# Waits for earlier landings between the issues of the first transfers

### Which function is being tuned?

```python
xn = rms_norm(x, norm_mix_g[l])
z = jnp.einsum("bsd,dc->bsc", xn, w_in[l])        # 1024 x 3072: B, C, h, q, k, v
y_conv = short_gated_conv(gb, gc, hh, conv_w[l], conv_b[l])
y_attn = chunk_band_attention(q, k, v, q_norm_g[l], k_norm_g[l], rel_bias[l])
x = x + jnp.einsum("bsc,cd->bsd", y_mix, w_out[l])
xn = rms_norm(x, norm_mlp_g[l])
hid = jnp.square(jax.nn.relu(jnp.einsum("bsd,df->bsf", xn, w_mlp_in[l])))
x = x + jnp.einsum("bsf,fd->bsd", hid, w_mlp_out[l])
```

### Which lines change?

SyncE's program in the head gets ten waits. Each stands in front of an issue or a run of issues and holds SyncE until a transfer that it issued some places earlier has landed: the eight pieces of the first weights have a semaphore each (`first_in`), and so has each x unit (`xT_in`). The order of the issues, their sizes and the other engines' programs stay.

```diff
+            def weights_landed(n):
+                sp.wait_ge(first_in[n], 16)
+
+            def x_landed(n):
+                sp.wait_ge(xT_in[n], 16)
+
             x_unit(0)
             first_weights(0, 1, 2)
             x_unit(1)
             first_weights(3)
+            weights_landed(0)
             x_unit(2)
-            first_weights(4, 5)
+            weights_landed(1)
+            first_weights(4)
+            weights_landed(2)
+            first_weights(5)
+            x_landed(1)
             x_unit(3)
-            first_weights(6, 7)
+            weights_landed(3)
+            first_weights(6)
+            x_landed(2)
+            first_weights(7)
+            weights_landed(4)
             x_unit(4)
+            weights_landed(5)
             x_rows(OWN)
+            x_landed(3)
             x_rows(1)
+            weights_landed(7)
             x_unit(5)
             x_rows(2)
             x_unit(6)
```

### What did one profiled run look like?

One profiled execution on the slowest core, in us unless ns is written; L12 is line 12 of the kernel. 1 busy time (PEld: TensorE's weight loads), 2 busy tenths in 40 slices (PEclk: granted clock), 3 DMA queues, 4 the chain that ended last, 5 costly groups with the idle time before them and its releaser, 6 DMA issues.

```text
span 226.9 us, 2749 instructions; the slowest of 8 cores (225.5 to 226.9 us)
## 1 busy us (share of the span) xinstructions
PE 218.1 (96%) x1064; PEld 176.0 (78%) x1064; DVE 174.2 (77%) x183; ACT 140.5 (62%) x152; POOL 28.8 (13%) x19
## 2 busy tenths in 40 slices
PE   8798999999999998999999999999999999999993
PEld 8366888767788877888988787888888888888882
DVE  2587677889899824656775799989999999998832
ACT  2564977556981525665435498498878787878600
POOL 1214500000083850002500000000000000000000
PEclk9889999999999999999999999999999999999999
DMA  5999999999997995338788599999999999998002
GB/s 114 286 343 319 334 332 344 331 339 284 313 278 205 271 277 161 116 109 207 230 232 302 211 263 321 321 347 326 344 344 331 339 341 342 348 329 329 7 0 92
DMA packets 11743, 60.48 MB, mean 267 GB/s; under 512 B 1491, under 2 KB 1747, under 8 KB 5714
## 3 DMA queue, kind: packets, MB, share of 16 engines
q1 hardware_dynamic: 11586, 60.30, 83.5%
q10 hardware_dynamic: 144, 0.01, 0.1%
HBM read 59.26 MB, written 0.52 MB: 263 GB/s over the span
## 4 chain that ended last, share of the span: by engine, by line
PE 73%; DVE 13%; DMA 4%; POOL 4%; ACT 2%; issue 1%; SPq 1%; DVEq 0%; POOLq 0%; ACTq 0%
PE ps L912 20%; PE ps L914 20%; PE ps L913 20%; DVE wlo L651 6%; PE ps L1026 4%; POOL t L391 4%; DMA xraw<-x_first 3%; PE ps L1017 2%; PE ps L1005 2%; DVE xlo L642 2%; PE ps L1113 2%; PE ps L936 1%; DVE wlo L646 1%; DMA us<-ext 1%; PE ps L918 1%; PE ps L917 1%
## 5 line engine op out<-in xcount | busy, mean ns | idle before, releaser
L651 DVE TENSOR_TENSOR wlo<-raw,whi 128x2048 fp32r<-128x2048 f32 x36 | 83.0, 2319 | 9.7 <-ACT whi L430 9.2
L430 ACT ACTIVATE whi<-raw 128x2048 fp32r<-128x2048 f32 (+1 forms) x45 | 75.3, 1683 | 12.4 <-PE ps L914 9.6
L912 PE MATMUL ps<-whi,xhi 128*128 128x512 f32 x112 | 45.9, 410 | 3.0 <-DVE wlo L646 1.8
L913 PE MATMUL ps<-whi,xlo 128*128 128x512 f32 x112 | 44.3, 395 | 0.0
L914 PE MATMUL ps<-wlo,xhi 128*128 128x512 f32 x112 | 44.2, 395 | 0.0
L912 PEld LDWEIGHTS ps<-whi,xhi 128*128 128x128 f32 x112 | 21.2, 190 | 11.1 <-issue 2.8
L912 PE MATMUL ps<-whi,hT 128*128 128x512 f32 x64 | 25.3, 395 | 0.4 <-DVE hT L859 0.4
L912 PE MATMUL ps<-whi,hidT 128*128 128x512 f32 x64 | 25.6, 400 | 0.0
L914 PEld LDWEIGHTS ps<-wlo,xhi 128*128 128x128 f32 x112 | 21.4, 191 | 4.7
L913 PE MATMUL ps<-whi,hidT 128*128 128x512 f32 x64 | 24.9, 390 | 0.0
L913 PE MATMUL ps<-whi,hT 128*128 128x512 f32 x64 | 24.9, 389 | 0.0
(11 more groups left out here) (116 smaller groups left out, 295.1 us busy)
## 6 DMA issues: line engine op xcount, KB each, us to landing
raw<-w_all SPq DMA_DIRECT2D x37, 1024.0 KB, 12.3
raw_more<-w_all SPq DMA_DIRECT2D x9, 1024.0 KB, 12.4
bias<-bias SPq DMA_DIRECT2D x8, 320.0 KB, 4.2
raw<-w_first SPq DMA_DIRECT2D x8, 256.0 KB, 7.3
xback<-xtok SPq DMA_DIRECT2D x4, 512.0 KB, 15.6
xraw<-xT SPq DMA_DIRECT2D x3, 512.0 KB, 13.1
xraw<-x_first SPq DMA_DIRECT2D x4, 256.0 KB, 7.2
cprm<-convp SPq DMA_DIRECT2D x1, 1024.0 KB, 10.5
```

The costliest lines, as they stand in the source:

```text
L430: return act.activation(o, i, ACT.Copy, **kw)
L651: vec.tensor_tensor(low_of(g), raw_of(g), whi[:, g % NHI].bitcast(F32), ALU.subtract).then_inc(s["lo_v"], 1)
L912: mm(o, lhs(0, j), hi_, start=start and j == 0, stop=False)
L913: mm(o, lhs(1, j), hi_, start=False, stop=False)
```

### What were the times without the change?

| | before |
|---|---|
| median of 3 runs | 228.65 us (228.39 to 229.12) |
| the profiled execution's time | 228.72 us |
| its span, slowest core | 226.9 us (cores 225.5 to 226.9) |
| TensorE busy | 218.1 us, 96% |
| VectorE, ScalarE busy | 174.2 us, 77%; 140.5 us, 62% |
| DMA moved | 60.48 MB, mean 267 GB/s |
| pieces of the first weights, issue to landing | 7.3 us (median of 8) |
| first x units, issue to landing | 7.2 us (median of 4) |
| first 50 us: idle of GpSimd before its gains, for x units 1 and 3 | 11.5 us in 2 waits |
| first issue of a 1 MB group of weights | 12.20 us |

### What did the forecast say?

TensorE was taken to bound the kernel after the head; an earlier x tile and a shorter low part, 0.7 + 0.8 = 1.5 us at best, capped at about 1.4, were taken as 1.1 us: 227.5 us, range 226.3 to 229.3 us.

### Did it help?

The edit cost 1.0% of the run time.

With the waits the kernel takes 230.76 us (median of 20 runs, 228.91 to 232.7) against 228.19 us (median of 20 runs, 227.62 to 229.45): a ratio of 1.010, 95% interval 1.008 to 1.0121. It is slower by 1.0%, and its runs lie further apart than those of before. The ratio leaves out the two longest runs with the waits (232.53 and 232.7 us, whose cores had the full clock like the others), and in the experiments the times leave out every execution in which two to six cores had a mean granted clock of 0.82 to 0.91, as happened with every kernel there, while the core means leave out only such cores. The two medians differ by 2.6 us, or 1.1%.

A forecast was written before the change was run, and what follows sets the result against it.

The forecast's parts named there:

- TensorE bounds the kernel after 20 us: After 20.04 us TensorE's matmuls follow almost without a gap, so the change gains only what it moves that start.
- The step that failed first: In the head, holding later transfers back frees bandwidth, so the second x tile lands 0.5 to 1 us earlier.
- The term of 0.7 us: Gain in the head from the second x tile landing earlier, priced at 0.7 us.
- nothing else in it waits on a late transfer: In the head, the whole chain behind the second x tile moves earlier with it, by 0.5 to 1 us.
- The row of 193 GB/s from 4 to 8 us: Head, 4 to 8 us: DMA engines 92% busy at only 193 GB/s while eleven or more transfers are already queued.
- The second gain: Unit 3's low part, 2.32 us beside GpSimd's gain of unit 4, shortens if VectorE comes 1 us earlier; 0.8 us.
- The price: Whole-kernel gain taken as 1.1 us, after the cap of about 1.4 us and part lost to the new waits.
- The way to the other side: Head: queue runs dry, unit 4 lands 2 to 4 us late, TensorE waits; about 230.5 us, slower's chance 0.18.

### Why was the prediction wrong?

The main cause of the measured outcome (230.76 us for 228.19) is that, with at most five transfers in flight at each held issue, the DMA engines move less while the data of the head (the first 20 us) come in: 4.68 MB by 20 us for 5.13 MB before. The x units that TensorE needs next then come later, and TensorE waits on the cores where they come last. What shows it is how the time follows the distance to the awaited landing, with ten waits each time and on one chip: three places in front, a core took 230.9 us in the mean; five (the change), 227.7 us; nine, 226.6 us; with no waits, 226.4 us. Three and five stand at the same issues; the waits of nine begin four issues later, as earlier issues have no transfer so far in front. In the same order the eight cores moved 3.78, 4.55, 5.16 and 5.13 MB in the mean by 20 us (the last figure from an execution at another time).

Point by point. (An x unit is a piece of the transposed input, numbered from 0 as in the program. Units 1, 3, 4 and 5 are multiplied by a gain on GpSimd, ScalarE writes the high part of a unit, VectorE subtracts it to get the low part, and then TensorE can multiply the unit; what it multiplies with one unit is a group.)

- That TensorE bounds the kernel after 20 us, and that the change can be worth only what it moves in the start of that stretch, held for most cores. It left out one thing behind the head: a transfer of two rows at 71 us. On the slowest core it took 4.16 us for 2.43 us, TensorE stood 1.90 us and the granted clock fell to 0.79 in the mean of 8 us; that core ended 2.8 us later although its head was on time. In a second record of the change this came on one core again (3.93 us, and TensorE stood 1.68 us). Why the transfer is slow on such a core stays open: it moved more weights from 60 to 80 us than before (302 GB/s for 257), but two cores at 297 and 312 GB/s had no delay.
- The step that failed first: "some of that bandwidth went to later transfers. With them held back I expect the tile to land 0.5 to 1 us earlier". It took the rate for a fixed sum that would pass to the early transfers. But holding the later ones back lowered the rate (252 GB/s for 307 from 8 to 12 us in the mean of eight cores, 194 for 324 on the slowest), and the early ones got little of it: GpSimd could start on unit 1 at 9.2 us for 9.5 us (means of eight cores), and at 9.7 us in the second record of the change. The term of 0.7 us was 0.3 us or nothing. The row of 193 GB/s from 4 to 8 us was also misread: at 4 us seven transfers had been issued on that core, and the eleventh only at 5.9 us.
- That "nothing else in it waits on a late transfer" failed as well, and it is what turned the sign. Unit 3 came 0.6 us later (14.2 us for 13.6), unit 4 0.8 us (17.8 for 17.1), unit 5 1.5 us (23.5 for 22.0). The forecast had let unit 4 land near 17 us as before; three of eight cores had it after 18 us.
- The second gain was to be that the low part of unit 3 no longer runs beside GpSimd's gain of unit 4, and it was priced at 0.8 us. The low part did become short, but not by VectorE coming earlier (17.3 us in the mean, before and after): the gain came later. It took 0.7 us on seven of eight cores after the change and on two before; on the slowest core it stayed at 2.39 us. It was worth nothing, as TensorE's stand only moved: before, it stood 1.0 to 1.3 us for unit 3 on five cores; with the waits it stood 0.9 to 2.3 us for the late unit 4 on seven (core 4 below).
- The price was 1.1 us of gain and the measured one is a loss of 2.6 us. The way to the other side, that the queue runs dry, unit 4 comes late and TensorE waits for it after its fourth group, was told with about 230.5 us and was given a chance of 0.18. That is the direction of what happened on the slow cores, but that its number is near the measured time is in part luck: unit 4 was late by 0.8 us in the mean, and by 1.9 us at most, and not by the 2 to 4 us of its text, and part of the loss came from what it did not price. One such part is the granted clock: the core where TensorE stood 2.30 us for unit 4 then had a clock of 0.79 in the mean of 24 to 32 us, some 1.7 us as an estimate (0.21 x 8). The other is the small transfer at 71 us.
- The time is that of the slowest of eight, and the forecast was made for one core. Before, the cores lie within 1.4 us; with the change the mean core of the 20 runs took 226.7 us, but 22% of the cores took over 227.5 us and the longest 230.9. On the chip of the series above the mean core lost 1.3 us as well.

Core 4 before, for the second gain (start us, us, engine, line, operation):

```profile
17.02 2.03 POOL L396 TENSOR_TENSOR xraw<-xraw,pv 128x1024 f32<-128x1024 f32 x1 [2.08 <-DMA xraw<-xT]
17.21 2.38 DVE L642 TENSOR_TENSOR xlo<-xraw,xhi 128x512 fp32r<-128x512 f32 x1
```

and the same core with the waits:

```profile
17.22 0.69 DVE L660 TENSOR_TENSOR xlo<-xraw,xhi 128x512 fp32r<-128x512 f32 x1
17.38 2.28 POOL L414 TENSOR_TENSOR xraw<-xraw,pv 128x1024 f32<-128x1024 f32 x1 [2.22 <-DMA xraw<-xT]
...
22.07 0.50 PE L930 MATMUL ps<-whi,xhi 128*128 128x512 f32 x1 [1.00 <-DVE xlo L660]
```

Core 7, the slowest, with the waits:

```profile
17.27 1.99 POOL L414 TENSOR_TENSOR xraw<-xraw,pv 128x1024 f32<-128x1024 f32 x1 [1.01 <-DMA xraw<-xT]
17.43 2.39 DVE L660 TENSOR_TENSOR xlo<-xraw,xhi 128x512 fp32r<-128x512 f32 x1
```

VectorE's 0.69 us of work ends 0.56 us after GpSimd's on core 7. By the Trainium skill, "SBUF — State Buffer", section "SBUF: two separate sides", a GpSimd operation that reads SBUF and a VectorE operation with two inputs from SBUF lock one another out for a whole instruction, whichever starts first; the trace agrees, as on core 4 with the waits VectorE starts first and takes 0.69 us, and GpSimd takes 2.28 us where 1.90 us is its time alone.

The same page of the Trainium skill, section "The DMA setup-cost knee", gives each transfer a fixed part of about 2 us, mostly its completion, that does not shrink with its size. With landings three places in front the transfers of 256 KB took 3.3 to 4.6 us from issue to landing (medians by core, units and pieces), of which 256 KB at 340 GB/s make 0.8 us, so here the rest is 2.5 to 3.8 us, above the page's figure. That such a part is hidden while enough other transfers fill the engines is how the runs are read here: nine in flight kept the rate, five and three did not.

The Trainium skill's "DMA: Bandwidth & Descriptors", section "Rules for kernel authors", says of overlap with compute to issue a transfer early and to wait for it late; by that rule the change, which issues later, would lose, and it did, though with nine places in front the later issues cost hardly anything.

### What carries over to other kernels?

A queue of small transfers needs more of them in flight than the busy share of the DMA engines suggests: here waits for the landing five places in front cost 9% of the bytes moved in the first 20 us, and nine places cost none. An estimate from the kernel before would have warned of it: 7.3 us from issue to landing at 307 GB/s are 2.2 MB, or eight to nine transfers of 256 KB. A shorter time from issue to landing is no gain by itself; read when the data arrive, and the GB/s of the stretch. When the time is that of the slowest core, look at the spread over the cores and over several runs: over 20 runs the median core took 226.5 us with the waits, close to the 226.4 us of before in later runs, and the kernel still lost 1%.

### What did the runs show of the hardware that was not expected?

The DMA engines' busy share hardly told of the loss. From 8 to 12 us on the slowest core it was 0.92 with the change and 1.06 before, while the rates were 194 and 324 GB/s; in the mean of the eight cores it fell from 1.00 to 0.95 and the rate from 307 to 252 GB/s. Only on one core, with landings three places in front, did the share fall with the rate (0.37, 107 GB/s). A share near 1 with a low rate appears already before the change, from 4 to 8 us (0.92 with 193 GB/s). So the share says little of how fast the packets go.

A stand of TensorE can cost more than its own length. After 2.30 us on one core in the head and 1.90 us on another at 85 us the granted clock fell to 0.79 in the mean of 8 us, a matmul step taking 0.43 us for 0.23; after 2.09 us on a third core it stayed at 1.00.
